# One product for both directions' gate inputs, and a norm tile spread over the first head's slots

## The diff under test

The small weights are laid out as forward gate input, forward time step, backward gate input, backward time step, 16 columns each. The gate inputs of both directions come from one product with the first 48 of these columns; its columns 16 to 31 are the forward time step's and that part of the result is not used. The two token tiles of mixer 1 go to the two column halves of TensorE's array, and so to partitions 0 to 63 and 64 to 127 of one bank, alternating for each k. One semaphore tells of the whole product, after which VectorE makes the two or four copies. The small weights are loaded in four pieces rather than two. The third tile's norm keeps its squares, sums and reciprocal root ahead of mixer 0; its eight scalings (VectorE) and applies (ScalarE) go one each into the slots 0 to 7 of mixer 0's first head, ahead of the slot's own work on each of the two engines.

```diff
 PE  mixer_front
-                for d in range(2):
+                bk = begin("af", w, M.NTL - 1, 1)
+                for k in range(8):
                     for tl in range(M.NTL):
-                        bk = begin("af", w, d, tl)
-                        acc(bk[0:16, :], [(sv[:, k, 16 * d:16 * d + 16], hT[:, k, M.tok(tl)]) for k in range(8)]) \
-                            .then_inc(*inc("f_af", w, d, tl))
+                        ins = e.matmul(bk[64 * tl:64 * tl + 48, :], sv[:, k, 0:48], hT[:, k, M.tok(tl)],
+                                       start=(k == 0), stop=(k == 7), tile_position=(0, 64 * tl))
+                ins.then_inc(*inc("f_af", w))
                 bk = begin("dtp", w)
                 for c in range(M.NCK):
-                    ins = acc(bk[:, c * 32:(c + 1) * 32], [(hT[:, k, M.chunk(c)], sv[:, k, 32:64]) for k in range(8)])
+                    ins = acc(bk[:, c * 32:(c + 1) * 32].rearrange("p (d h) -> p d h", d=2),
+                              [(hT[:, k, M.chunk(c)], sv[:, k, :].rearrange("p (d h) -> p d h", d=2)[:, :, 16:32])
+                               for k in range(8)])
                 ins.then_inc(*inc("f_dtp", w))
-                e.wait_ge(*at("afT", w, 1, M.NTL - 1))
+                e.wait_ge(*at("afT", w, M.NTL - 1, 1))
 ACT
-            def norm_apply(i, t):
-                for k in range(8):
+            def norm_apply(i, t, ks=range(8)):
+                for k in ks:
...
-            for t in range(3):
+            for t in range(2):
                 norm_mod(1, t)
+            norm_squares(1, 2, sq8)
+            norm_rstd(1, 2)
...
                     for s in range(M.NS + 1):
                         if h > 0:
                             gla_back(M, h - 1, s)
+                        elif w == 0 and s < 8:
+                            norm_apply(1, 2, [s])
 DVE
-            def norm_scale(i, t):
+            def norm_scale(i, t, ks=range(8)):
                 e.wait_ge(*at("rstd", i, t))
-                for k in range(8):
+                for k in ks:
...
-                norm_scale(i + 1, 2)
+                if i == 2:
+                    norm_scale(3, 2)
...
-                for d in range(2):
-                    for tl in range(M.NTL):
-                        e.wait_ge(*at("f_af", w, d, tl))
-                        e.tensor_copy(M.afT[32 * d:32 * d + 16, tl * 512:(tl + 1) * 512], banks.of("af", w, d, tl)[0:16, :]) \
-                            .then_inc(*inc("afT", w, d, tl))
+                e.wait_ge(*at("f_af", w))
+                for tl in range(M.NTL):
+                    for d in range(2):
+                        e.tensor_copy(M.afT[32 * d:32 * d + 16, tl * 512:(tl + 1) * 512],
+                                      banks.of("af", w, M.NTL - 1, 1)[64 * tl + 32 * d:64 * tl + 32 * d + 16, :]).then_inc(*inc("afT", w, tl, d))
...
+                        elif w == 0 and s < 8:
+                            norm_scale(1, 2, [s])
 POOL
-                load(("lr", w), 8, [w_in[:, 3072:3104], w_in[:, 5664:5696]], ("f_dtp", w))
+                load(("lr", w), 8, [w_in[:, 3072:3088], w_in[:, 5664:5680], w_in[:, 3088:3104], w_in[:, 5680:5696]], ("f_dtp", w))
```

## The computation

```python
h = _rmsnorm(x, lw['norm_mix']) * (1 + sc2) + sh2
q, k, v, r, af, ab, z, xbc, dtf, dtb = split(h @ lw['w_in'])   # af, ab, dtf, dtb: 16 columns each
def log_gate(lr, d):
    pre = lr @ lw['gla_w_a2'][d] + lw['gla_b_a'][d]             # (tokens, 16) @ (16, 512)
    return log_sigmoid(pre) / 16                                # then 4 heads x 128
log_gate(af, 0); log_gate(ab, 1)
dt = softplus(dtf or dtb + dt_bias)
```

## Where the time went without the edit

| | |
|---|---|
| median of 3 runs | 1575.15 us (1570.81 to 1610.33) |
| the profiled execution's own time | 1571.18 us |
| its span, slowest core | 1569.6 us (cores 1556.2 to 1569.6) |
| TensorE matmul busy | 1369.8 us, 87% |
| VectorE busy | 651.5 us, 42% |
| ScalarE busy | 645.2 us, 41% |
| GpSimd busy | 205.3 us, 13% |
| granted TensorE clock, mean of that core | 0.963 |

### Profiler output for the unedited kernel

How to read it: one execution, slowest core, us unless ns; L and a number is a source line. 1 busy time by engine, 2 the same in 40 slices (tenths; PEclk the granted TensorE clock), 3 DMA queues, 4 the chain that set the end, 5 groups by cost and what they waited for, 6 DMA issues and landing times.

```text
span 1569.6 us, 26208 instructions; the slowest of 8 cores (1556.2 to 1569.6 us)
## 1 busy us (share of the span) xinstructions
PE 1369.8 (87%) x9118; PEld 720.2 (46%) x9118; DVE 651.5 (42%) x1315; ACT 645.2 (41%) x1460; POOL 205.3 (13%) x202
## 2 busy tenths in 40 slices
PE   3689999999987788778877997897669999999997
PEld 3344444444433445544444446555444444444444
DVE  2421221212357546746666427827854121211134
ACT  3811111100556637616776436756646111110045
POOL 1110111011021230311111004004000000000100
PEclk9699999999999999989999999999889999999998
DMA  9939666788078784334322632014004444333504
GB/s 236 155 42 126 87 94 93 97 99 84 4 81 108 108 108 82 52 43 59 38 42 37 101 55 42 2 28 55 2 1 54 54 54 55 46 37 38 56 1 161
DMA packets 186708, 106.64 MB, mean 68 GB/s; under 512 B 77629, under 2 KB 183382, under 8 KB 186582
## 3 DMA queue, kind: packets, MB, share of 16 engines
q0 software_dynamic: 172320, 85.24, 44.1%
q1 hardware_dynamic: 14262, 19.73, 3.8%
HBM read 179.70 MB, written 10.49 MB: 121 GB/s over the span
## 4 chain that ended last, share of the span: by engine, by line
PE 68%; DVE 9%; ACT 8%; issue 7%; DMA 5%; SPq 1%; DVEq 0%; POOL 0%; ACTq 0%; POOLq 0%
PE PS L499 59%; DVE SB L1412 2%; ACT SB L1062 2%; DMA SB<-ffn_w_in 2%; DMA SB<-xin 2%; PE PS L704 2%; DVE SB L1451 1%; DVE SB L1423 1%; PE PS L794 1%; PE PS L515 1%; DMA SB<-w_mod 1%; ACT SB L996 1%; DMA y<-SB 1%; DVE SB L1199 1%; DVE SB L1321 1%
## 5 line engine op out<-in xcount | busy, mean ns | idle before, releaser
L499 PE MATMUL PS<-SB 128*128 128x512 bf16 (+4 forms) x5816 | 1080.5, 344 | 61.4 <-DVE SB L1471 14.5
L499 PEld LDWEIGHTS PS<-SB 128*128 128x128 bf16 x5816 | 505.2, 99 | 609.7 <-issue 91.2
L1212 DVE TENSOR_TENSOR SB<-SB,PS 128x512 bf16<-128x512 f32 x132 | 90.3, 687 | 368.3 <-PE PS L499 359.9
L954 ACT ACTIVATE SB<-PS 128x512 f32<-128x512 f32 x132 | 78.4, 597 | 373.2 <-PE PS L499 373.1
L1205 DVE SCALAR_TENSOR_TENSOR SB<-PS,SB 128x512 f32<-128x512 f32 x96 | 71.7, 750 | 213.8 <-PE PS L499 213.7
L928 ACT ACTIVATE SB<-SB 128x512 bf16<-128x512 f32 x96 | 53.1, 618 | 164.6 <-DVE SB L1205 164.6
L1062 ACT ACTIVATE SB<-PS,SB 128x128 f32<-128x128 f32 x384 | 108.4, 377 | 24.5 <-DVE SB L1451 17.5
L1588 POOL DMA_DIRECT2D SB<-ffn_w_in x44 | 38.7, 885 | 458.5 <-PE PS L499 356.3
L1451 DVE TENSOR_TENSOR SB<-SB 128x512 bf16<-128x512 f32 x96 | 66.5, 703 | 21.7 <-ACT SB L1062 21.7
L1199 DVE TENSOR_TENSOR SB<-SB 128x512 f32<-128x512 f32 x96 | 60.8, 686 | 28.0 <-ACT SB L934 27.7
L1588 POOL DMA_DIRECT2D SB<-w_in x52 | 46.2, 898 | 192.0 <-PE PS L499 192.0
(11 more groups left out here) (155 smaller groups left out, 1193.4 us busy)
## 6 DMA issues: line engine op xcount, KB each, us to landing
SB<-ffn_w_in POOLq DMA_DIRECT2D x44, 512.0 KB, 8.6
SB<-w_mod POOLq DMA_DIRECT2D x18, 1024.0 KB, 16.0
SB<-ffn_w_out POOLq DMA_DIRECT2D x16, 704.0 KB, 8.2
SB<-w_in POOLq DMA_DIRECT2D x16, 512.0 KB, 8.5
SB<-w_in POOLq DMA_DIRECT2D x8, 1024.0 KB, 11.1
SB<-w_out POOLq DMA_DIRECT2D x8, 1024.0 KB, 10.8
SB<-xin SPq DMA_DIRECT2D x12, 512.0 KB, 19.2
SB<-w_in POOLq DMA_DIRECT2D x24, 256.0 KB, 6.7
```

The costliest lines, as they stand in the source:

```text
L499: ins = e.matmul(out, lhsT, rhs, start=(i == 0), stop=(i == last))
L954: e.activation(tmp[n % 3], banks.of("g", i, b, jj, t), AF.Silu).then_inc(*inc("sgt", i, b, jj, t))
L1212: e.tensor_tensor(actT[:, 2 * b + jj, t * 512:(t + 1) * 512], tmp[n % 3], banks.of("u", i, b, jj, t), ALU.mult).then_inc(*inc("actT", i, b ...
```

## A guess before measuring

At the two mixer openings TensorE was taken to wait for the gate inputs, VectorE and ScalarE. Context 1 us plus latent 3.5 us made 4.5 us off 1575.15: 1570.6 us, in 8 of 10 cases between 1563 and 1578.

## On the chip

New time over old: 1.0041, so close to no change.

The kernel became slower. Its median is 1583.08 us against 1575.15 us before; the ratio is 1.0041, with a 95% interval of 1.0025 to 1.0057, so 6.5 us (0.41% of 1575.15) and clear of zero. The medians go by all nine executions of each kernel, the ratio leaves out the disturbed ones, two before and four after, all above 1610 us; the others are 1570.8 to 1577.4 us before and 1579.4 to 1583.1 us after.

A forecast was written before the change was run, and what follows sets the result against it.

The forecast's parts named there:

- the context opening is 5.6 us shorter: Context opening: gate-input products halved from 16 to 8 and the third tile's norm moved away, so gates start 5.6 us earlier.
- 4.5 us of it are repaid in the first head: First context head: the norm moved in, with VectorE and ScalarE waiting for each other, costs 4.5 of 5.6 us; net 1 us.
- the latent opening returns 3.5 us: Latent opening: 16 products for 32, copies after them all; gates 3.3 to 4.9 us earlier, counted as 3.5 us.
- the rest runs on from there without slack, and all else is below the noise: Behind the latent opening: gates, scans and output follow without slack; bank rotation and two more weight transfers are below the noise.
- The strongest way to the other side: First head stretched by say 8 us, latent opening returning only 3 us, shifted banks adding 2 us: 1576.6 us; no chance given.

## Afterwards

### Why the prediction was wrong

Forecast were 1570.6 us and a small gain; measured were 1583.08 us against 1575.15 us, 0.41% slower (interval 0.25 to 0.57%). The main cause is the spreading of the third tile's norm over the first context head: alone, with the gate products as before, it makes the kernel 0.40% slower (0.23 to 0.57%). By the stages of its profiled execution, 4.7 us of the loss lie in the context opening and the first head and some 4 us behind them, and how these come about is open. The gate product alone leaves the time where it was (ratio 1.0001, 0.9983 to 1.0018). Two steps of the prediction failed: what the first head repays, and that nothing else changes behind the two openings. Stages below are medians over the cores.

- **That the context opening is 5.6 us shorter: nearly right.** TensorE's first gate products came 5.4 us earlier after the gate inputs (3.64 us in place of 9.08), but ScalarE's first gate exponential came only 4.4 us earlier after the third tile's reciprocal root (6.85 us in place of 11.28). The first apply, in slot 0, stands ahead of the gates on ScalarE; it takes 0.81 us, after a wait of 0.33 us, from the gain.
- **That 4.5 us of it are repaid in the first head: the first step that failed.** The head went from 17.17 to 24.56 us, 7.4 us, more than the opening had returned, so the net is 3.0 us lost and not 1 us won. The estimate weighed the moved work, 5.2 us of VectorE and 5.8 us of ScalarE, against the idle time of a 16 us stretch, and named their waiting for each other without giving it a price of its own. In the head, by an estimate from the rows, some 4 us go with that waiting and 3.1 us with TensorE's clock. In slot 4 ScalarE must first apply a piece that VectorE scales only after all of its slot 3; it waited 3.46 us, and the silu that frees a bank for TensorE, whose input had been ready since 458.33, had its table load at 463.78. TensorE waited 3.08 us for that silu. With pieces of 64 tokens in place of 512, which still cost about half of ScalarE's time for them, the head still took 22.1 us and ScalarE still waited 3.0 us; but the one execution of that kernel took 1574.24 us, as long as the kernel before (1573.87 us), so in the total the volume of the work may count for more than in the head. With the full pieces two to a slot in slots 0 to 3 the wait in slot 4 was gone, and the kernel was level with the one before (1.0003, 0.9992 to 1.0014), though its first head still took 22.3 us and only 1.6 of the 6.8 us between it and the kernel after lie in the opening and the first head. That the place of the pieces decides over the loss is shown; that it does so through the wait in slot 4 alone is not. The Trainium skill, "PSUM — Partial Sum Buffer", section "Engine vs sequencer instructions", says that the queues of ScalarE and VectorE are strictly first in, first out; by that, ready work waits behind an instruction that is not ready, and the trace agrees, with the ready silu behind 3.46 us of waiting and 0.81 us of apply.
- **That a clock change costs nothing: never said, but assumed.** Before, TensorE had its low-clock stretch at the end of the context opening, behind 4.57 us of idle time, in the head's first projections:

```profile
449.10:452.50 3.40, 3.40 (x15) 1.27 (x12) 1.04 (x4) 1.39 (x5) 0.00 (x0) 0.50 1.45 195
```

It cost nothing there, as the next products waited for VectorE: they began 2.9 us after the first gate exponential, in both kernels. After, the lower clock stands in the first head, which ran at 0.79 of full clock where 16 us of it had 0.98 before; TensorE had been idle for 2.71 us just before the first such stretch and for 3.08 us as the second began. Two groups of products on the head's path took 7.34 and 3.47 us in place of 5.79 and 1.89 us, 3.1 us together. The eight 512-column products at 3.47 us are 434 ns each, the 1.2 GHz level, and 236 ns at 1.89 us, the 2.4 GHz level. The Trainium skill, "TensorE: Matmul & The Clock Gate", section "Wait — 56ns, not 53.3ns?", has 426.7 and 215.7 ns for such products at the two levels, which agrees with these rows within a tenth.
- **That the latent opening returns 3.5 us: right in size.** It went from 35.50 to 31.62 us, 3.9 us, as 16 products took 1.91 us in place of 6.57 us for 32, and the four copies came behind them.
- **That the rest runs on from there without slack, and all else is below the noise: the second step that failed.** The latent heads 0 to 2 took 114.80 us in place of 111.30, the fourth up to the convolutions 102.76 in place of 101.07, and the SSD groups 222.04 in place of 219.97: 7.3 us together, as much as the first head's stretch, for a term that was put at nothing. In heads 1 and 2 the order of the work and the busy time of VectorE and ScalarE were the same, and only TensorE's clock had gone from 1.00 to 0.96 and 0.92. With the latent opening put back and the rest left changed, the heads 0 to 2 took 111.50 us again and the kernel 1.0021 (1.0006 to 1.0035) of before: in this kernel the opening's gain and the heads' loss go together and nearly cancel. The short opening alone doesn't bring it about, though: with only the gate product changed, five cores took 111.6 to 111.7 us for these heads and three 113.7 to 113.9 us.
- **The strongest way to the other side was named rightly** (a first head stretched by 8 us; 7.4 us were measured) but priced at 1576.6 us, as it still counted 3 us returned by the latent opening; the stages behind it took those back.

What stays open: what makes the granted clock fall in latent heads whose waits are the same, and with it most of what lies behind the first head. The heads 0 to 2 took 111.3 us (before), 111.5 (latent opening put back), 111.7 (product alone), 111.8 (spread alone), 112.5 (norm in the early slots), and 114.3 to 114.9 us in the three kernels that have both the one product and a piece in every slot. No run varied the clock by itself; the nearest to it are cores of one execution that ran the same program at different clocks (shown below). Nor is the share of the shifted PSUM banks settled (the one product takes one bank where there were two or four, so later tiles lie in other banks): with the banks put back the kernel took 1.0018 (0.9997 to 1.0038) of before, and that interval overlaps the change's.

### What to carry to other kernels

Before work is moved into the slots of two engines that run in fixed order, look past their idle time: for every slot, ask which instruction each engine will stand at, what the other must finish before it gets there, and which ready work queues up behind. A moved piece belongs in slots where its producer is still ahead; here the same work cost 0.4% in slots 0 to 7 and nothing measurable in slots 0 to 3, although the head itself stayed 5.1 us longer than before even there. And a gain of a few microseconds in front of a long chain of short waits is not safe until the granted clock of the stretches behind it has been read.

### What the runs showed of the hardware

Products of 48 columns sent in turn to the two column halves ran side by side: 16 in 1.91 us, 0.12 us each, against 1.89 / 8 = 0.236 us for the same 48-column products of the context, which go to one half, and 6.57 / 32 = 0.205 us for the 16-column products of before. The Trainium skill, "TensorEngine Tiling (Array Packing)", section "Key Properties", says that different tiles can load and multiply in parallel; the row agrees.

The same stretch of a latent head, with waits of the same kind and nearly the same length ahead of it, ran at either clock. Before:

```profile
739.61 0.38 PE L654 MATMUL PS<-SB 128*128 128x256 bf16 x2 [1.66 <-DVE SB L1321]
740.80 0.38 PE L654 MATMUL PS<-SB 128*128 128x256 bf16 x2 [0.81 <-DVE SB L1321]
...
741.44 2.35 PE L499 MATMUL PS<-SB 128*128 128x512 bf16 x16
```

After:

```profile
745.57 0.38 PE L657 MATMUL PS<-SB 128*128 128x256 bf16 x2 [2.01 <-DVE SB L1329]
746.76 0.38 PE L657 MATMUL PS<-SB 128*128 128x256 bf16 x2 [0.81 <-DVE SB L1329]
...
747.47 3.91 PE L499 MATMUL PS<-SB 128*128 128x512 bf16 x16
```

The 16 products take 3.91 us in place of 2.35 us. Such stretches go with a difference of 3.5 us in three heads between two kernels with equal work, about as much as the latent opening's change was worth.

Cores of one execution differ in the same way. With only the gate product changed, this is latent head 2 on core 0 and on core 7, from its first gate exponential to that of head 3:

```profile
766.00:807.60 41.60, 32.77 (x233) 17.89 (x230) 27.46 (x68) 29.56 (x76) 7.87 (x7) 1.00 0.36 45
```

```profile
771.90:815.10 43.20, 35.88 (x233) 18.72 (x230) 27.43 (x68) 29.52 (x75) 7.78 (x7) 0.92 0.34 44
```

Program, VectorE time and ScalarE time are the same; at a clock of 0.92 in place of 1.00 the head took 1.6 us more.
